# Order of VectorE's work in the backward scan slots: rows and fading, rotary step, addition

### Which function is being tuned?

```python
CHUNK = 128
def step(carry, inp):              # over the chunks; the backward scan runs on flipped inputs
    st, dec = inp
    return carry * dec[..., None, None] + st, carry
...
states = jnp.einsum('bcsgn,bcsgep->bcgepn', bc, decay_to_end[..., None] * xc)
chunk_decay = jnp.exp(acum[:, :, -1])
_, states_in = lax.scan(step, init, (states by chunk, chunk_decay by chunk))
...
qh, kh = rotary(q), rotary(k)      # t1*cos - t2*sin, t2*cos + t1*sin
```

### Which lines change?

In the 24 backward slots VectorE's order was rotary step, split and fill of the rows, fading, addition. It becomes split and fill, fading, rotary step, addition. No operation is added or taken away, and the other engines' programs stay as they were. The forward slots keep their order.

```diff
-            def back_step(j):
+            def fade(j):
 
                 dve.wait_ge(sem["b_state"], state_ready(j))
                 if j >= 2:
...
                 now, following = state[:, j % 3, :], state[:, (j + 1) % 3, :]
                 nc.vector.tensor_tensor(by_head(following), by_head(now), per_head(st["total"][:, NT - 1 - j, HEADS:]),
                                         ALU.mult).then_inc(sem["f_kept"], 1)
+
+            def back_step(j):
+                following = state[:, (j + 1) % 3, :]
                 dve.wait_ge(sem["f_kept"], j + 1)
                 dve.wait_ge(sem["b_added"], j + 1)
                 nc.vector.tensor_tensor(following, following, work[:, :], ALU.add).then_inc(sem["b_state"], 1)
...
                         fill_rows(slot - first_round)
-                    back_step(slot)
+                    fade(slot)
...
             for slot, unit in enumerate(units):
-                if slot >= first_forward:
-                    scan(slot)
+                scan(slot)
                 if unit.rope:
...
                     rotate(unit)
                 if slot < first_forward:
-                    scan(slot)
+                    back_step(slot)
```

### What did one profiled run look like?

The page is one execution under the profiler, slowest core; times in us unless marked ns, Lnnn a source line. Parts: engine busy times, 40 slices in busy tenths (PEclk is TensorE's granted clock), DMA queues, the critical chain, the costliest instruction groups (busy, mean ns, idle before and its releaser), DMA issues. The chain is left out here.

```text
span 3739.2 us, 57842 instructions
## 1 busy us (share of the span) xinstructions
PE 3572.1 (96%) x20917; PEld 2806.4 (75%) x20917; DVE 2067.0 (55%) x4446; ACT 1443.2 (39%) x3718; POOL 1505.7 (40%) x1386
## 2 busy tenths in 40 slices
PE   6999999999988899999999997999999995999998
PEld 5887887887766577777777775777777774888887
DVE  2283065228435443554355435888888885555554
ACT  3123122312211034223432345878878884222222
POOL 4444444445245664676466643423423332000000
PEclk9999999999989999999999998999999997999999
DMA  4434343423245645444554335654643444444443
GB/s 163 172 102 141 124 134 101 135 83 96 72 161 192 202 138 191 136 147 137 163 183 130 126 116 140 155 131 120 155 115 111 137 127 153 155 156 156 156 157 102
DMA packets 366929, 520.82 MB, mean 139 GB/s; under 512 B 23308, under 2 KB 253268, under 8 KB 364628
## 3 DMA queue, kind: packets, MB, share of 16 engines
q1 hardware_dynamic: 330131, 402.15, 34.1%
q0 software_dynamic: 27072, 94.39, 8.6%
q10 hardware_dynamic: 9472, 20.97, 1.6%
HBM read 333.52 MB, written 183.89 MB: 138 GB/s over the span
## 5 line engine op out<-in xcount | busy, mean ns | idle before, releaser
L1816 ACT ACTIVATE attn_p_sb<-attn_p_sb,attn_o_sb 128x256 f32<-128x256 f32 (+1 forms) x1152 | 535.1, 466 | 183.3 <-DVE attn_o_sb L1850 177.9
L1850 DVE CUSTOM_DVE_ANT_0 attn_p_sb<-attn_s_ps,attn_mask 128x256 f32<-128x256 f32 (+1 forms) x1152 | 368.8, 376 | 43.7 <-PE attn_s_ps L1749 43.6
L1097 PE MATMUL late_out<-h_hi,late_w_hi 128*128 128x512 f32 x1152 | 339.4, 438 | 16.1 <-POOL late_w_lo L876 14.6
L1640 POOL COPY attn_q_apart<-attn_q 128x128 f32<-128x128 f32 (+2 forms) x256 | 136.4, 533 | 523.9 <-PE attn_s_ps L1749 517.8
L287 POOL TENSOR_TENSOR front_w_hi<-front_w_raw,one 128x1024 fp32r<-128x1024 f32 x80 | 152.8, 1910 | 473.4 <-PE front_out L582 468.9
L1097 PEld LDWEIGHTS late_out<-h_hi,late_w_hi 128*128 128x128 f32 x1152 | 221.1, 194 | 111.8 <-issue 56.3
L476 DVE SCALAR_TENSOR_TENSOR front_acc<-front_chan,front_consts,front_acc 128x1024 f32<-128x1024 f32 (+2 forms) x144 | 295.3, 2050 | 5.1
L1097 PE MATMUL late_out<-h_hi,late_w_lo 128*128 128x512 f32 x1152 | 287.1, 392 | 0.0
L1097 PE MATMUL late_out<-h_lo,late_w_hi 128*128 128x512 f32 x1152 | 284.5, 389 | 0.0
L1762 PE MATMUL attn_pt_ps<-ident,attn_p_sb 128*128 128x128 f32 x1920 | 278.7, 282 | 0.4 <-ACT attn_p_sb L1816 0.4
L876 POOL TENSOR_TENSOR late_w_lo<-late_w_raw,late_w_hi 128x512 fp32r<-128x512 f32 x144 | 191.6, 1331 | 204.5 <-ACT late_w_hi L1234 203.1
(11 more groups left out here) (218 smaller groups left out, 7090.3 us busy)
## 6 DMA issues: line engine op xcount, KB each, us to landing
front_w_raw<-w_in POOLq DMA_DIRECT2D x84, 512.0 KB, 4.2
output_parts<-s_o SPq DMA_DIRECT2D x24, 1584.0 KB, 6.6
late_w_raw<-w_in POOLq DMA_DIRECT2D x144, 256.0 KB, 3.8
s_o<-attn_o_sb SPq DMA_DIRECT2D x128, 264.0 KB, 3.0
late_xb<-s_xb SPq DMA_DIRECT2D x48, 640.0 KB, 6.1
s_zs<-front_stage SPq DMA_DIRECT2D x48, 256.0 KB, 2.2
s_v<-front_stage SPq DMA_DIRECT2D x48, 256.0 KB, 2.1
s_states<-late_state SPq DMA_DIRECT2D x24, 512.0 KB, 3.3
```

What stands on the lines that cost most here:

```text
L1097: last = nc.tensor.matmul(out[u][:, :], w[s][:, k, :], h[:, k, half], start=first, stop=h is h_lo and k == KT - 1)
L1640: nc.gpsimd.tensor_copy(dst[:, r * n:(r + 1) * n], src[:, at]).then_inc(sem["a_apart"][p - 1], 1)
L1816: last = nc.scalar.activation(cut, cut, ACT.Exp, scale=-1.0, bias=o_sb[g // 4 % ring][:, g % 4, h, VW:OW], accum_out=o_sb[g // 4 % ring][: ...
L1850: last = nc.vector.tensor_tensor_reduce(out=p_sb[g % 4][:, h, 0:width], in0=s_ps[g % 2][h][:, 0:width], in1=mask[:, step.pattern.strip(ste ...
```

### How long did it take before?

| | |
|---|---|
| median of 3 runs | 3749.71 us |
| profiled execution | 3740.76 us, span 3739.2 us |
| busy over the span | TensorE 96%, VectorE 55%, ScalarE 39%, GpSimd 40% |
| backward slots, 1140 to 1180 us | TensorE 31.57 of 40 us, VectorE 20.19, GpSimd 19.77; clock 1.00 |
| backward slots, 1220 to 1260 us | TensorE 34.90 of 40 us, VectorE 20.28, GpSimd 27.99; clock 0.91 |
| forward slots, 1400 to 2249 us | TensorE 836.40 of 849 us; clock 0.99 |

### Faster or slower?

New time over old: 0.9947, so faster.

| | before | changed |
|---|---|---|
| median | 3749.71 us | 3731.89 us (3725.97 to 3736.59, 5 runs) |
| ratio to before | | 0.9947, 95% interval 0.9932 to 0.9962 |
| profiled execution | 3740.76 us, span 3739.2 us | 3731.89 us, span 3730.3 us |
| from the first to the last of the state's products | 209.61 us | 196.54 us |

The kernel became faster by 0.53%, 17.8 us by the medians. The two profiled executions lie only 8.9 us apart, because that of before was one of its quicker ones: 29 further executions of the kernel before took 3735.75 to 3759.22 us, median 3750.23. Single spans are therefore not compared here. What is compared is the medians, and the stretch from the start of the first to the start of the last product of the backward state, which is read from one profiled execution of each kernel.

The account below looks back on a forecast made before the run. TensorE sets the pace, held up by VectorE: 24.5 us of waits go, up to 10 us more from slow spells, about a third kept back; likely gain 25 us, so 3725 us, range 3711 to 3739.

Parts of the forecast that it names:

- The step that VectorE's filling and addition hold TensorE up, and that most of their waits (6.8 and 17.7 us) go: First 24 units of the late stage: TensorE waits for VectorE's filling and addition; at most 24.5 us of waits go.
- The step that SyncE's row store holds back a later load, so that the loop over two slots gets shorter: SyncE's queue: row store waited 20.6 us for the split; two-slot loop shortens some 2.6 us with rows, at most 1.4 elsewhere.
- The step that slow spells after waits give back up to 10 us more: State's products on TensorE: 3.36 us after a wait instead of 1.88; about five slow spells could return up to 10 us.
- The step that the loop through load, weighing and sums stays near two slots, so that a third is kept back: Loop through load, weighing and sums stays near two slots' length, so about a third of the summed gain is kept back.
- what follows simply began earlier: Forward scan after the backward slots: keeps TensorE busy 98% of the time and should simply begin earlier.
- The rival that the rotary step starts later and frees its output late: Rotary step behind fading frees its output bank late; TensorE waits up to 0.5 us per unit, about 3760 us; slower 0.03.

### Why was the prediction right, and where its sum was not?

**The main cause.** The gain came from SyncE. Its queue runs in order. Before, the store of the split rows stood in it ahead of the load of x for a later chunk, and waited for VectorE's split, which stood behind the rotary step: 43.0 us of waiting over 12 slots. With the split ahead of the rotary step it was 1.6 us. With VectorE's new order kept and the store alone made to wait again, the kernel took 3747.09 us, a ratio to before of 0.9995 (0.9983 to 1.0006), and the stretch of the state's products took 209.50 us (before 209.61, changed 196.54). With VectorE's old order and the row stores alone put at the end of the slot in SyncE's queue, the ratio was 0.9968 (0.9958 to 0.9979), a gain of some 12 us, where the whole change has 0.9947 (0.9932 to 0.9962).

**The way from SyncE to TensorE.** Two transfers stood behind the row store. One is the load of x: it feeds GpSimd's weighing, the rotary sums follow in GpSimd's queue, and VectorE's next rotary step waits for the sums. The other is the store of the second half of `stage`, the buffer of the rotary step's output: the second half of the next rotary step waits until it has landed. The addition for which TensorE waits follows the rotary step. In the six pairs of slots with rows, the time from the end of a rotary step's first half to the end of its second, which waits for the store, was 49.9 us in all before and 41.8 changed; from there to the next first half, over load, weighing and sums, it was 61.2 and 54.9. With the row stores alone moved these were 39.0 and 59.5 us, with the store held again 50.9 and 58.6. So by the traces the larger part went over the store of `stage`, on single executions; no run moved the two transfers apart, and their shares are not shown.

**The step that VectorE's filling and addition hold TensorE up, and that most of their waits (6.8 and 17.7 us) go.** This is the term that failed. The filling's wait went to 0, but that for the addition rose to 19.5 us. Those waits name the last link of a loop, and in these runs shortening VectorE's links alone did not make their sum smaller by much. With SyncE's store held again they were 24.8 us, all of it at the addition, and no time was won. With only the fading moved ahead of the rotary step the addition's wait fell to 10.4 us, the filling's rose to 12.8 us, and the ratio was 1.0007 (0.9997 to 1.0017).

**The step that SyncE's row store holds back a later load, so that the loop over two slots gets shorter.** That the row store holds the loop back was right, and it was the cause. The prediction counted it as an addition to VectorE's part and priced the loop by VectorE's operations alone (2.6 us for two slots with rows). It counted 20.6 us of SyncE's waiting and overlooked the 22.4 us at the other kind of row store, and it did not see the store of `stage` that is held back with the load.

**The step that slow spells after waits give back up to 10 us more.** It was right in kind, and its bound held. TensorE's busy time for the same matmuls in the stretch fell by 6.6 us (183.13 to 176.55), with the granted clock up from 0.96 to 0.98. Of 12 waits ahead of the state's products before, five were followed by products of 2.5 to 3.6 us in place of 1.9; of 11 in the changed kernel, two were. Such a spell of the kernel before, after a wait of 1.95 us for the addition:

```profile
1252.50:1255.50 3.00, 2.96 (x5) 1.26 (x5) 1.92 (x3) 0.00 (x0) 2.02 (x2) 0.60 0.77 302
```

The clock of that window, 0.60, lies near the lower of the two levels, 1.2 GHz (0.50); the 11 us behind the stretch had 1.00, which is 2.4 GHz. Where no wait was left, in the run with the sums ahead of the weighing, the clock was 1.00 throughout the stretch. How much comes back does not follow from the sum of the waits: with the row stores alone moved, idle time fell further, from 26.5 to 17.1 us, and matmul time only to 181.6 us, at a clock of 0.96.

**The step that the loop through load, weighing and sums stays near two slots, so that a third is kept back.** The limit was the right one. In the changed kernel 20.0 us of idle time were left in the stretch. With GpSimd's rotary sums ahead of its weighing, so that they no longer waited for the load, that was 0, the stretch took 170.96 us and the kernel 3710.01 us. So idle time and clock together still held 25.6 us there. That edit lets the stores of `stage` go earlier too, so it does not tell the two ways apart.

**The sum.** Forecast 3725 us, gain 25 (a third kept back of 24.5 + 10 leaves 23); measured 3731.89 us, gain 17.8. In the stretch the terms were 6.5 us of idle time (at most 24.5 had been put in) and 6.6 us of matmul time (at most 10), together 13.1. The idle time was a quarter of its term, so that the forecast came within 7 us is in part luck. The remaining 4.7 us by the medians were not traced; single executions of the kernel before differ by up to 23 us. Its profiled execution was quick behind the stretch: from the last product to the first matmul of the attention it took 987.1 us, the changed kernel's 993.4, and those of the five other kernels 996.0 to 1001.8. So this pair of traces can't show whether what follows simply began earlier.

**The rival that the rotary step starts later and frees its output late.** It did not show: in the changed kernel's backward slots TensorE never waited for a unit's output to be taken.

**Open.** Whether moving the fading adds anything once the rows go first. With the rows alone first the ratio was 0.9965 (0.9951 to 0.9978) and the stretch 199.81 us, against 0.9947 (0.9932 to 0.9962) and 196.54 us for the whole; the intervals overlap. Open too is how much of the gain went over the load of x and how much over the store of `stage`.

### What carries over to other kernels?

A wait of the pacing engine names the last link of a loop. Before it is counted as a gain, follow the loop once round, through the queues that issue the transfers, and ask which link would be late even if that one were quick. In an in-order queue an operation that waits holds back what stands behind it, so a store that needs a late result belongs behind the transfers that are ready. And look at every transfer that stands behind it, not only at the one that you have in mind.

### What did the runs show of the hardware?

VectorE's filling and fading stretched in some slots in which GpSimd worked at the same time; the addition, with one operand in PSUM, took 1.21 to 1.22 us in all 24 slots. In the changed kernel:

```profile
1219.41 1.21 DVE L1337 TENSOR_TENSOR late_state<-late_state,late_work 128x1024 f32<-128x1024 f32 x1
...
1220.40 1.28 POOL L876 TENSOR_TENSOR late_w_lo<-late_w_raw,late_w_hi 128x512 fp32r<-128x512 f32 x1
1220.65 2.12 DVE L1330 TENSOR_TENSOR late_state<-late_state,table 128x1024 f32<-128x1024 f32 x1
```

The fading, 1.22 us as a rule, took 2.12 us and ended 1.09 us after GpSimd's subtraction. The two copies of a filling took 1.85 us together across such a subtraction before, and 0.35 us without; three of the four waits for the filling in the kernel before followed fillings of 1.85 to 1.87 us.

It also went the other way: in the kernel before, a fading that began together with such a subtraction took 1.22 us, and the subtraction 2.37 us where 1.29 is its median.

The Trainium skill, in "SBUF — State Buffer", section "Who interferes with whom", says that a VectorE instruction with two SBUF inputs contends with a GpSimd instruction that reads SBUF, that the shared port pair is an exclusive lock, and that the order of issue decides which of the two blocks. The row of 2.12 us agrees, by the profile's rough spans for GpSimd; no run here took the two apart.
